# Reordering the second tile's attention, retention and head 1 ahead of the first expert gathers

## The edit

On the second tile TensorE now does the attention's last product before head 1's queries, then the three retention projections in a row, the retention scores, head 1's queries, the product with the values, and head 1's scores. ScalarE and VectorE follow in the matching order. VectorE's selection for head 1 moves from before the rotation of the retention queries to between dot products 1 and 2 of round 0. GpSimd's wait for the attention's result moves behind the copy of round 0's indices.

```diff
@@ gathers, GpSimd
                         pool.wait_ge(idx_copied, i * 2 + (r0 + 1))
+                        if p == 0:
+                            pool.wait_ge(a_ready, 2)
                         for r in range(RING):
...
-            pool.wait_ge(a_ready, 2)
             for p in range(2 * LAYERS):
@@ ScalarE
             keep_latent_sums(1)
+            keep_attended(1)
+            keep_rv(1)
+            gate_of_retention(1)
             keep_query(0, 0, 1)
-            keep_attended(1)
+            root_of_group_norm(1)
+            keep_retained(1)
             gate_exps(0, 0, (1,))
-            keep_rv(1)
-            root_of_group_norm(1)
-            gate_of_retention(1)
-            keep_retained(1)
@@ VectorE
             heads(0, 0, (0,))
-            heads(0, 0, (1,))
             rotary(1, 0)
+            swish_of_retention(1)
             decay_scores(1)
             group_norm(1)
-            swish_of_retention(1)
             gate_retained(1)
...
-            expert_round(0, 0)
+            expert_round(0, 0, lambda r: heads(0, 0, (1,)) if r == 2 else None)
@@ TensorE
             latent_sums(1)
-            queries(0, 0, 1)
             attended_values(1)
-            scores(0, 0, 1)
             pe.wait_ge(a_ready, 2)
             project("rq", 1)
             project("rv", 1)
+            project("rg", 1)
             retention_scores(1)
+            queries(0, 0, 1)
             retain(1)
-            project("rg", 1)
+            scores(0, 0, 1)
             transpose_retained(1)
```

## The computation

```python
# layer 0: one projection feeds sparse attention and retention
x = x + concat([attention, silu(rg) * group_norm(retention(rq, rk, rv))]) @ w_o
...
# every layer: each token picks 8 heads x 16 experts of 16384
s1, s2 = q[:, :, 0] @ keys[0].T, q[:, :, 1] @ keys[1].T
v1, i1 = top_k(s1, 16); v2, i2 = top_k(s2, 16)
sv, ci = top_k(all_sums(v1, v2), 16)
eidx = i1[ci // 16] * 128 + i2[ci % 16]
gate = softmax(sv)
out = sum_k gelu(h . u[eidx_k]) * gate_k * v[eidx_k]
```

## Where the time went without the edit

| what | value |
|---|---|
| median of three runs | 1612.82 us |
| the profiled execution's own time | 1613.7 us |
| its span | 1612.0 us |
| TensorE matmul busy | 1023.5 us (63%) |
| VectorE busy | 1104.1 us (68%) |
| GpSimd busy | 686.5 us (43%) |
| expert gathers, bytes | 536.90 MB in 512 gathers |
| DMA over the span | 626.37 MB, mean 389 GB/s |
| chain that ended last | DMA 78%, PE 12%, DVE 6%, issue 2% |

### One profiled run, no edit

One profiled execution on the slowest core, in us unless ns is written; L12 is line 12 of the kernel. 1 busy time (PEld: TensorE's weight loads), 2 busy tenths in 40 slices (PEclk: granted clock), 3 DMA queues, 4 the chain that ended last, 5 costly groups with the idle time before them and its releaser, 6 DMA issues.

```text
span 1612.0 us, 20978 instructions
## 1 busy us (share of the span) xinstructions
PE 1023.5 (63%) x6998; PEld 537.5 (33%) x6998; DVE 1104.1 (68%) x2846; ACT 461.9 (29%) x1437; POOL 686.5 (43%) x566
## 2 busy tenths in 40 slices
PE   7999857665555566557645668646675547655563
PEld 6796433332223233223323335312333213111111
DVE  1745586668777777986457779899458878754444
ACT  2221322332221433323212333323132123322222
POOL 0002443434434464574334344565344345454551
PEclk9999878787778888878878789878897778777777
DMA  9046999999999999999999999999999999999994
GB/s 382 15 169 251 372 421 420 421 420 421 422 413 421 415 393 421 421 395 421 421 421 422 420 420 405 415 405 421 420 408 421 421 414 398 421 421 421 422 419 193
DMA packets 87315, 626.37 MB, mean 389 GB/s; under 512 B 9648, under 2 KB 10416, under 8 KB 12720
## 3 DMA queue, kind: packets, MB, share of 16 engines
q0 software_dynamic: 73728, 536.90, 80.7%
q1 hardware_dynamic: 13488, 88.20, 13.5%
HBM read 624.02 MB, written 1.05 MB: 388 GB/s over the span
## 4 chain that ended last, share of the span: by engine, by line
DMA 78%; PE 12%; DVE 6%; issue 2%; ACT 1%; DVEq 0%; ACTq 0%; POOL 0%; POOLq 0%
DMA ring<-experts_dram,idx_now 78%; PE pm L1149 6%; PE side L1396 2%; PE side L1149 2%; DVE ring L965 2%; DVE conv_buf L1012 2%; PE pm L1292 0%; ACT act_v L582 0%; ACT diag_all L589 0%; ACT L600 0%; DMA x_tok<-x_dram 0%; PE pm L1143 0%; PE pm L1273 0%; PE pm L1224 0%; POOL ring L426 0%
## 5 line engine op out<-in xcount | busy, mean ns | idle before, releaser
L426 POOL DMA_INDIRECT ring<-experts_dram,idx_now x512 | 669.6, 1308 | 757.9 <-DMA ring<-experts_dram,idx_now 508.1
L1396 PE MATMUL side<-ring,diag_all 64*64 64x512 f32 x2048 | 629.2, 769 | 549.1 <-ACT diag_all L589 549.1
L965 DVE SCALAR_TENSOR_TENSOR ring<-ring,h_tok 128x1024 f32<-128x1024 f32 x512 | 609.7, 1222 | 219.9 <-DMA ring<-experts_dram,idx_now 213.3
L1396 PE MATMUL pm<-ring,diag_all 64*64 64x512 f32 x2048 | 628.9, 769 | 0.0
L1396 PEld LDWEIGHTS side<-ring,diag_all 64*64 64x64 f32 x2048 | 177.6, 173 | 953.1 <-ACT diag_all L589 587.9
L578 ACT ACTIVATE ge<-hb 128x4 f32<-128x4 f32 x128 | 26.3, 205 | 876.3 <-DVE ring L965 876.1
L1396 PEld LDWEIGHTS pm<-ring,diag_all 64*64 64x64 f32 x2048 | 176.6, 173 | 0.0
L589 ACT ACTIVATE diag_all<-ident,act_v 128x64 f32<-128x64 f32 x512 | 136.4, 336 | 10.5
L1012 DVE SCALAR_TENSOR_TENSOR conv_buf<-conv_buf,chan_sb 128x128 f32<-128x128 f32 x480 | 128.8, 343 | 0.0
L1149 PEld LDWEIGHTS side<-h_t,wbuf 128*128 128x128 f32 x1024 | 115.9, 192 | 14.8 <-issue 14.3
L1149 PE MATMUL side<-h_t,wbuf 128*128 128x128 f32 x1024 | 119.4, 277 | 0.3 <-DMA wbuf<-wq_dram 0.3
(11 more groups left out here) (192 smaller groups left out, 778.4 us busy)
## 6 DMA issues: line engine op xcount, KB each, us to landing
wbuf<-wq_dram SPq DMA_DIRECT2D x32, 1024.0 KB, 9.8
wbuf<-w_dram SPq DMA_DIRECT2D x24, 1024.0 KB, 9.5
ring<-w_in_dram SPq DMA_DIRECT2D x5, 2048.0 KB, 22.3
wbuf<-w_o_dram SPq DMA_DIRECT2D x8, 1024.0 KB, 8.1
ring<-experts_dram,idx_now POOLq DMA_INDIRECT x512, 11.8
gain<-gains_dram SPq DMA_DIRECT2D x7, 512.0 KB, 13.4
ring<-w_in_dram SPq DMA_DIRECT2D x1, 1696.0 KB, 10.0
x_tok<-x_dram SPq DMA_DIRECT2D x2, 512.0 KB, 5.1
```

Of the source, the lines that this page charges most:

```text
L426: pool.indirect_dma_start(ring[:, r, :], None, table[layer], bass.IndirectOffsetOnAxis(idx_now[:, half, r:r + 1], 0)) \
L965: dve.scalar_tensor_tensor(out=ring[:, r, 0:D], in0=ring[:, r, 0:D], scalar=1.0, in1=h_tok[:, t, :], op0=ALU.mult, op1=ALU.mult, accum_out ...
L1396: step = pe.matmul(acc[half][c][j * HALF:(j + 1) * HALF, :], diag[rows, r % (2 * BATCH), :], ring[rows, r, D + c * COLS:D + (c + 1) * COLS ...
```

## Measured

Change in run time: +0.59%.

The changed kernel takes 1622.05 us, the median of six executions (1621.15 to 1627.82), against 1612.67 us for the kernel before on the same chip: 9.4 us more, a ratio of 1.0059 with a 95% interval of 1.0049 to 1.0069. In a second session it took 1622.22 against 1613.48 us, 1.0056 (1.0040 to 1.0073).

What follows compares the result with a forecast made beforehand. The prediction took the bytes moved before the DMA saturates for good as the bound: 1.8 MB missing by 191 us cost 4.3 us, perhaps another microsecond from TensorE, most of it staying: 1617.5 us, likely between 1612.5 and 1622.

Steps and rivals of the forecast that it cites:

- What sets off the loss: Round 0: VectorE's two dots (2.3 us) and head 1's selection (9.4 us) come before dots 2 and 3 release the first activations.
- the sum: DMA bytes by 191 us: 19.6 MB before, 17.8 MB changed; the 1.8 MB missing cost 4.3 us at 424 GB/s.
- The earlier start of the gathers: Attention ends about 2.4 us earlier; first gather near 135.7 instead of 139.4 us; slot 9's 10.9 us wait goes.
- the forecast's strongest rival: Retention ends by 166 us, gather backlog bridges head 1's selection, 3.7 us gain stays: about 1609 us; faster by over 0.2%: 0.12.
- The first dry spell: Before round 1: gathers run dry near 187 us, indices copied about 188 instead of 178.7, first bytes near 191.
- colder, later TensorE in round 0 may leave another microsecond: TensorE in round 0, colder and later, may add another microsecond to the 4.3 us.
- Later stages are DMA-bound, so most of it stays: After round 0: the DMA bounds later stages, so most of the loss reaches the end.
- Retention's end: Retention's last product, behind head 1's queries (3.7 us), ends near 170.6 instead of 168.2 us; slots 11 to 15 about 2 us later.

## Afterwards

### Why the prediction was wrong

Slower was forecast, and it was slower, but by 9.4 us and not by 4.7, and 1622.05 us lies just outside the range that ended at 1622.0. What sets off the loss was right: head 1's selection holds back round 0, and the DMA runs dry. What follows from it was undersized: the sum closed at 191 us, as if the DMA were saturated for good from there.

The main cause of the measured outcome is the place of head 1's selection, VectorE's search for the 16 experts of that head. It takes 9.4 us. Before, it ran while VectorE would have waited for retention's projections; now VectorE idles 8.38 and 12.10 us there, and the selection stands between dots 1 and 2 of round 0, where dots, TensorE's products and the freeing of the gather slots all wait for it. With the selection moved alone, and TensorE's order as before, the kernel took 1620.33 against 1614.07 us: 6.3 us. With the selection left out of the changed kernel (head 1 taking over head 0's picks) it took 1616.92 us, 3.7 us over the kernel before instead of 8.7 to 9.4. So it accounts for 5 to 6 of about 9 us.

Times of the changed kernel below are aligned: shifted so that an early projection, which no change touches, begins when it did before. The lag is the bytes that the DMA had moved less than in the kernel before by the same aligned time. Point by point:

- The earlier start of the gathers held. The first was forecast near 135.7 us and went out at 134.6 and 136.2 us in two profiles (139.4 before); slot 9's came 9 and 11 us sooner. None of it lasted to 191 us. So the forecast's strongest rival, that retention ends by 166 us and the earlier gathers bridge the selection, didn't come about: retention ended at 168.3 and 170.0 us, and the DMA ran empty.
- The first dry spell held up to 191 us. The copy of round 1's indices was forecast near 188 us and came at 188.2 and 189.9; 17.8 MB were forecast for 191 us and 17.9 were moved (50 x 0.295 + 13 x 0.239), against 19.6 before. That is about the 4.3 us of the sum.
- The step that failed is the term behind it: that a "colder, later TensorE in round 0 may leave another microsecond". The lag was 1.7 MB at 191 us, but 3.6 to 3.8 MB, 9 us, at 251 us: 4.5 to 5 us came behind 191 us, where the sum had one at most. First, the dry spell didn't end there: 111 GB/s flowed in the 2 us behind, and by 211 us the lag was 2.7 and 3.2 MB in two profiles, 1.0 to 1.5 more. Second, the chain of computing had slipped 10.5 and 11 us, more than the DMA: round 1's first dot began at 220.37 us before and at 230.9 and 231.3 after. So TensorE freed the slots for round 2 late, the copy of its indices waited 6.16 and 4.65 us, and the DMA dipped a second time (307 against 420 GB/s for 10 us in the first profile), which added 0.4 to 1.1 MB. With the selection for heads 2 and 3 moved behind round 1's first four dots the gap between round 1's last gather and round 2's first shrank from 9.5 us (7.6 in the second profile) to 2.5, and the lag stayed at 2.7 MB. With the selection behind four dots, and ScalarE's exponentials for it out of their way, the first dry spell shrank instead (a lag of 0.9 MB at 211 us), but the second grew (3.3 MB at 251 us), and the kernel still took 1620.33 us.
- Of the colder TensorE little is seen. The changed kernel began round 0's products at a granted clock of 0.50 (1.2 GHz), at 1.06 to 1.11 us each instead of 0.59, but so did the kernel before; the slow products lasted 1.7 us longer than before in one profile and 0.8 us less in the other.
- "Later stages are DMA-bound, so most of it stays" held only in part. Of the 9 us that the DMA lagged at 251 us, 5 to 7 were left at 1560 us in the profiles (2.0 to 2.8 MB, over the changed kernel and the selection alone). Some of it came back where the kernel before had dips of its own: 394 GB/s between 550 and 600 us, for one, against 408 in the changed kernel. Removing the second dry spell alone brought no clear gain: 1621.82 us.
- Retention's end was forecast 2.4 us later. In two profiles it was 0.1 and 1.8 us later. In the first one eight matmuls of the attention took 3.70 us, at a granted clock of 1.00, instead of 5.40 at 0.67; the second took 5.40 too, so that is luck of the execution and not the change.

The rest of the change may cost something too. With head 1's queries and selection back at their old place the rest of the change took 1615.22 us, 1.2 us more than the kernel before beside it (interval -0.3 to +2.7); with the selection left out it was 3.7 us (-0.6 to +4.7). In both, round 1's indices were copied 4.7 to 4.9 us later than before and the DMA lagged by 0.9 to 1.0 MB at 191 us, as retention ended 1.8 to 2.0 us later and GpSimd needed 1.65 to 1.99 us for each of the gathers behind it. How much of this reaches the end, between nothing and some 4 us, these runs don't settle. Nor do the profiles show all of the medians' difference: aligned, both of the changed kernel's are 7 us over the one before, where the medians are 9.4 and 8.7 us apart.

### What to carry to other kernels

Work that an engine does while it would wait anyway can be free, and the same work behind the wait is not: here 9.4 us on an engine that is busy two thirds of the time cost 6 us of the whole. When a transfer queue runs dry, don't stop the sum at the first gap: ask how far the chain of computing that must free its next buffers has slipped (here 10.5 us, when the queue had slipped 4.3 at the first gap and 9 two rounds on). And not all of a gap reaches the end when later stages have dips of their own.

### What the hardware showed that was not expected

GpSimd's gather instruction mostly took 0.94 us while VectorE was idle or in the selection, and up to 1.99 us while VectorE ran dots, which read two operands from SBUF. With the selection left out, four gathers in a row took 1.98 or 1.99 us. Dots don't always slow it: among those of round 0 in the kernel before, the gathers at 173.97 and 177.49 us took 0.94 us, those at 171.70 and 175.22 took 1.97. The Trainium skill, "SBUF — State Buffer", section "🔬 SBUF: two separate sides", says that VectorE and GpSimd hold one pair of ports exclusively in turn, an instruction of VectorE with two SBUF inputs among those that do so against GpSimd's reads; the trace agrees in part, with 1.99 beside 0.94 us, though not for every gather beside dots.

The first 64 projection matmuls, which no change here touches, took 8.89 us in the profile before, 13.82 us in the first profile of the changed kernel and 7.31 us in its second (139, 216 and 114 ns each), and everything behind them moved along. The granted clock reads 1.00 from 10 to 30 us both in the profile before and in the first one after, so the profile doesn't say why. That is up to 8.9 us between two profiles of the same kernel, as much as the change; without aligning the traces by an untouched projection the windows would have been misread.
